# Decode keys turned in 32-by-32 blocks on VectorE, scores as two products over 64 rows

**Profiler page.** One profiled execution on the slowest core, in us unless ns is written; L12 is line 12 of the kernel. 1 busy time (PEld: TensorE's weight loads), 2 busy tenths in 40 slices (PEclk: granted clock), 3 DMA queues, 4 the chain that ended last, 5 costly groups with the idle time before them and its releaser, 6 DMA issues.

```text
span 2681.3 us, 35769 instructions
## 1 busy us (share of the span) xinstructions
PE 2560.4 (95%) x13969; PEld 2055.5 (77%) x13969; DVE 1396.2 (52%) x2235; ACT 939.4 (35%) x1837; POOL 392.6 (15%) x398
## 2 busy tenths in 40 slices
PE   7999999999999999999999899899989989999998
PEld 5788888888999999999985565565556556888897
DVE  5311124314443333344247788788878876655553
ACT  4123321112222222100115654664664666422221
POOL 1100001131100000011244203212311340100000
PEclk9999999999999999999989999999999999999999
DMA  4543334548876677674934045054152422544432
GB/s 134 163 128 110 110 100 135 146 136 220 224 202 183 181 189 198 174 205 135 244 114 92 23 109 126 5 123 104 31 120 49 90 67 83 183 141 133 134 123 93
DMA packets 401352, 352.52 MB, mean 131 GB/s; under 512 B 45121, under 2 KB 364553, under 8 KB 395001
## 3 DMA queue, kind: packets, MB, share of 16 engines
q1 hardware_dynamic: 392048, 331.61, 45.8%
q0 software_dynamic: 9136, 18.63, 2.1%
HBM read 249.71 MB, written 100.19 MB: 130 GB/s over the span
## 4 chain that ended last, share of the span: by engine, by line
PE 81%; DVE 7%; ACT 5%; issue 3%; DMA 2%; SPq 1%; POOL 1%; DVEq 0%; ACTq 0%; POOLq 0%
PE p_acc L832 14%; PE p_acc L837 14%; PE p_acc L836 14%; PE a_op L2074 5%; PE a_sb L2049 4%; PE a_sb L2050 3%; PE a_op L2071 3%; PE a_sa L2027 2%; PE a_sa L2030 2%; PE e_U L1391 2%; PE p_turn L866 2%; PE e_U L1392 2%; PE e_U L1393 2%; ACT a_e L1887 2%; PE a_sa L2028 2%
## 5 line engine op out<-in xcount | busy, mean ns | idle before, releaser
L832 PE MATMUL p_acc<-p_h_hi,p_w_hi 128*128 128x384 f32 (+1 forms) x1960 | 718.1, 366 | 1.4 <-DVE p_h_lo L662 1.4
L837 PE MATMUL p_acc<-p_h_hi,p_w_lo 128*128 128x384 f32 (+1 forms) x1920 | 687.1, 358 | 0.0
L836 PE MATMUL p_acc<-p_h_lo,p_w_hi 128*128 128x384 f32 (+1 forms) x1920 | 686.4, 358 | 0.0
L1918 DVE TENSOR_REDUCE a_nmax<-a_sa 128x1 f32<-128x1024 f32 (+7 forms) x384 | 347.0, 910 | 130.1 <-PE a_sa L2032 43.9
L1887 ACT ACTIVATE a_e<-a_sb 128x512 f32<-128x512 f32 (+3 forms) x640 | 310.6, 533 | 281.7 <-PE a_sb L2050 185.2
L832 PEld LDWEIGHTS p_acc<-p_h_hi,p_w_hi 128*128 128x128 f32 x1960 | 369.7, 189 | 35.8 <-issue 4.0
L837 PEld LDWEIGHTS p_acc<-p_h_hi,p_w_lo 128*128 128x128 f32 x1920 | 361.0, 188 | 30.5
L836 PEld LDWEIGHTS p_acc<-p_h_lo,p_w_hi 128*128 128x128 f32 x1920 | 361.8, 188 | 28.7
L2049 PE MATMUL a_sb<-a_q,a_k 128*128 128x512 f32 (+2 forms) x640 | 277.0, 436 | 21.1 <-ACT a_e L1887 18.1
L648 DVE TENSOR_TENSOR p_w_lo<-p_raw,p_w_hi 128x1024 fp32r<-128x1024 f32 x96 | 129.2, 1346 | 228.6 <-ACT p_w_hi L579 228.5
L2050 PE MATMUL a_sb<-a_q,a_k 68*128 68x512 f32 (+2 forms) x640 | 237.5, 374 | 0.0
(11 more groups left out here) (230 smaller groups left out, 3707.4 us busy)
## 6 DMA issues: line engine op xcount, KB each, us to landing
p_raw<-in_w_in SPq DMA_DIRECT2D x98, 512.0 KB, 5.4
s_k_raw<-in_cache_fox_k SPq DMA_DIRECT2D x32, 512.0 KB, 7.1
s_v_raw<-in_cache_fox_v SPq DMA_DIRECT2D x32, 512.0 KB, 6.3
s_k_raw<-in_cache_diff_k SPq DMA_DIRECT2D x32, 512.0 KB, 7.0
s_v_raw<-in_cache_diff_v SPq DMA_DIRECT2D x32, 512.0 KB, 6.4
a_q<-scratch_q_hi SPq DMA_DIRECT2D x32, 512.0 KB, 13.3
a_k<-scratch_k_hi SPq DMA_DIRECT2D x32, 512.0 KB, 15.2
e_pair<-scratch_gT SPq DMA_DIRECT2D x80, 192.0 KB, 2.7
```

The source lines that it names most:

```text
L832: nc.tensor.matmul(acc[a % 2][:, 0:n], hi, h_hi[p][:, k, at:at + n], start=(k == 0), stop=False)
L836: nc.tensor.matmul(acc[a % 2][:, 0:n], hi, h_lo[p][:, k, at:at + n], start=False, stop=False)
L837: last = nc.tensor.matmul(acc[a % 2][:, 0:n], lo, h_hi[p][:, k, at:at + n], start=False, stop=(k == DK - 1))
L1918: nc.vector.tensor_reduce(nmax[:, b % 2, c, col:col + 1], scores_of(ev[1]), axes, ALU.max, negate=True).then_inc(a_maxed, 1)
```

**Starting point.**

| What | Value |
|---|---|
| median of 3 runs | 2684.1 us (2682.94 to 2690.67) |
| the profiled execution's span | 2681.3 us |
| TensorE matmul busy, whole span | 2560.4 us (95%) |
| VectorE / ScalarE busy, whole span | 52% / 35% |
| decode units' stretch | about 603 to 1233 us |
| TensorE busy in 640:760 / 1000:1120 | 119.03 / 119.28 of 120 us, granted clock 1.00 |
| VectorE busy in the same two | 51.91 / 36.31 us |
| DMA busy share in 600:640 / 640:760 / 1000:1120 | 0.95 / 0.78 / 0.67 |
| one K load (512 KB), issue to landing | 3.9 / 7.1 / 10.8 us (min / median / max) |

**Reference program.**

```python
kf = jnp.concatenate([past_fk, fk], axis=1)      # 8 heads of 64; past: 1024 keys per sequence
s = jnp.einsum('bqhd,bkhd->bhqk', q, kf) * SCALE # + forget term, causal mask
p = jax.nn.softmax(s, axis=-1)
o = jnp.einsum('bhqk,bkhd->bqhd', p, vf)
kd = jnp.concatenate([past_dk, dk], axis=1)      # 4 heads, 2 maps of 64 each
s = jnp.einsum('bqhmd,bkhmd->bhmqk', q, kd) * SCALE # + relative bias
a = softmax(s)[:, :, 0] - lam * softmax(s)[:, :, 1]
o = jnp.einsum('bhqk,bkhe->bqhe', a, vd)
```

**Change tried.** The loads of `k_raw` put 32 keys and one head (64 numbers) on each group of 32 partitions, in 4 transfers per sequence where there was one. VectorE turns the 32-by-32 blocks from `k_raw` straight to `kT`, two instructions per sequence; event K has no TensorE part and no `turn` buffer any more. In `kT`, rows 0 to 63 belong to the first 512 keys and rows 64 to 127 to the other 512, and each feature half of 32 (`j`) has its own plane, so a score is the sum of two products over 64 rows. The queries are loaded by 8 transfers in place of 2, the new keys by 2 in place of 1.

```diff
-        k_raw = r_.sb("k_raw", [P, SEQS, KT, P])
+        k_raw = r_.sb("k_raw", [P, SEQS, 2 * KT, 2, 32])
-        kT = r_.sb("kT", [P, SEQS, PAST])
+        kT = r_.sb("kT", [P, SEQS, 2, PAST // 2])
-        q_bd, kT_new = late_s.sb("q_bd", [P, SEQS, 2, DEC_SEQ]), late_s.sb("kT_new", [P, SEQS * DEC_SEQ])
+        q_bd, kT_new = late_s.sb("q_bd", [P, 2, SEQS, 2, DEC_SEQ]), late_s.sb("kT_new", [HD, 2, SEQS * DEC_SEQ])
...
-                at(*slot(s0 + b), ("K", n, b, 0), ("K", n, b, 1))
+                at(*slot(s0 + b), ("K", n, b))
...
+    def keys_of(n, b, h, m):
+        half = cache("k", n, b)[h * 512:(h + 1) * 512, m * HD:(m + 1) * HD]
+        return half.rearrange("(t p) (j c) -> p t j c", p=32, c=32)
...
-                else:
-                    sp.wait_ge(turned, turn_at["K", n - 1, SEQS - 1, 1] + 1)
                 for b in range(SEQS):
-                    sp.dma_start(k_raw[:, b], cache("k", n, b)).then_inc(k_in[b], 16)
+                    if n:
+                        sp.wait_ge(k_turned, 2 * (SEQS * (n - 1) + b + 1))
+                    for h in range(2):
+                        for m in range(2):
+                            at = 64 * h + 32 * m
+                            sp.dma_start(k_raw[at:at + 32, b], keys_of(n, b, h, m)).then_inc(k_in[b], 16)
...
                 for m in range(2):
-                    sp.dma_start(q_bd[m * HD:(m + 1) * HD, :, m, :],
-                                 d["qT"][ft, m * HD:(m + 1) * HD, tok].rearrange("p (b t) -> p b t", b=SEQS)).then_inc(small_in, 16)
-                sp.dma_start(kT_new[:], d["kT"][ft, :, tok]).then_inc(small_in, 16)
+                    rows_m = slice(m * HD, (m + 1) * HD)
+                    for h in range(2):
+                        at = 64 * h + 32 * m
+                        for j in range(2):
+                            from_ = m * HD + j * 32
+                            sp.dma_start(q_bd[at:at + 32, j, :, m, :],
+                                         d["qT"][ft, from_:from_ + 32, tok].rearrange("p (b t) -> p b t", b=SEQS)).then_inc(small_in, 16)
+                    sp.dma_start(kT_new[32 * m:32 * m + 32], d["kT"][ft, rows_m, tok].rearrange("(j p) n -> p j n", j=2)).then_inc(small_in, 16)
...
             elif what == "K":
-                _, n, b, half = ev_
-                r = turn_at[ev_]
-                dve.wait_ge(turned, r + 1)
-                nc.vector.tensor_copy(kT[:, b, half * 512:half * 512 + 512], turn[r % 3][:]).then_inc(turn_taken, 1)
+                _, n, b = ev_
+                dve.wait_ge(k_in[b], S_K * (n + 1))
+                if n:
+                    dve.wait_ge(scored, n)
+                for j in range(2):
+                    nc.vector.transpose(kT[:, b, j, :].rearrange("p (t r) -> p t r", r=32), k_raw[:, b, :, j, :]).then_inc(k_turned, 1)
...
-            elif what == "K":
-                _, n, b, half = ev_
-                if half == 0:
-                    pe.wait_ge(k_in[b], 16 * (n + 1))
-                out = turn_slot(ev_)
-                for t in range(4):
-                    last = nc.tensor.transpose(out[:, t * P:(t + 1) * P], k_raw[:, b, half * 4 + t, :], ident[:])
-                last.then_inc(turned, 1)
...
-                for c in range(3):
+                for j in range(2):
+                    for h in range(2):
+                        half = slice(64 * h, 64 * h + 64)
+                        for b in range(SEQS):
+                            q = q_bd[half, j, b].rearrange("p m t -> p (m t)")
+                            nc.tensor.matmul(tab[b * 32:b * 32 + 32, h * 512:h * 512 + 512], q, kT[half, b, j, :],
+                                             start=(j == 0), stop=(j == 1))
+                for j in range(2):
                     for b in range(SEQS):
-                        q = q_bd[:, b].rearrange("p m t -> p (m t)")
-                        keys = kT[:, b, c * 512:(c + 1) * 512] if c < 2 else kT_new[:, b * DEC_SEQ:(b + 1) * DEC_SEQ]
-                        w = 512 if c < 2 else DEC_SEQ
-                        last = nc.tensor.matmul(tab[b * 32:b * 32 + 32, c * 512:c * 512 + w], q, keys, start=True, stop=True)
+                        q = q_bd[0:HD, j, b].rearrange("p m t -> p (m t)")
+                        last = nc.tensor.matmul(tab[b * 32:b * 32 + 32, PAST:KEYS], q, kT_new[:, j, b * DEC_SEQ:(b + 1) * DEC_SEQ],
+                                                start=(j == 0), stop=(j == 1))
                 last.then_inc(scored, 1)
```

More of the change, by code:

```diff
@@ L165, in project @@
     f_act, f_dve, lf_out, lf_stored = s.sem("f_act"), s.sem("f_dve"), s.sem("lf_out"), s.sem("lf_stored")
-    past_in, past_turned, line_made, new_in, nckS_stored = (s.sem(n) for n in (
-        "past_in", "past_turned", "line_made", "new_in", "nckS_stored"))
+    past_in, past_turned, line_made, lf_in, nckS_stored = (s.sem(n) for n in (
+        "past_in", "past_turned", "line_made", "lf_in", "nckS_stored"))
     bucket_in, rbw_made, wide_ready, wide_taken, wide_out, band_in, band_masked, band_stored = (s.sem(n) for n in (
         "bucket_in", "rbw_made", "wide_ready", "wide_taken", "wide_out", "band_in", "band_masked", "band_stored"))
-    lfT_in, cum_step, nck_stored = s.sem("lfT_in"), s.sem("cum_step"), s.sem("nck_stored")
-    k_in = [s.sem(f"k_in{b}") for b in range(SEQS)]
+    cum_step, nck_stored = s.sem("cum_step"), s.sem("nck_stored")
+    k_in, k_turned = [s.sem(f"k_in{b}") for b in range(SEQS)], s.sem("k_turned")
     small_in, v_in, sel_in, set_made = s.sem("small_in"), s.sem("v_in"), s.sem("sel_in"), s.sem("set_made")
@@ L287, in project @@
             taken_at[ev_[1:]] = n_taken[evictor(ev_[1])]
-        elif ev_[0] in ("H", "T", "K", "E") or ev_[:1] + ev_[2:] == ("F", 4):
+        elif ev_[0] in ("H", "T", "E") or ev_[:1] + ev_[2:] == ("F", 4):
             turn_at[ev_] = len(turn_at)
@@ L310, in project @@
     PASS0 = max(acc_at[a] for a in acc_at if a[0] < NT) + 1
-    S_SMALL, S_V = 16 * 11, 16 * 5
+    S_SMALL, S_V, S_K = 16 * 18, 16 * 5, 16 * 4
     def unit(n):
@@ L321, in cache @@
         src = src.rearrange("b n h m e -> b n (h m e)" if diff and name == "k" else "b n h e -> b n (h e)")
-        return src[g * SEQS + b].rearrange("(t p) n -> p t n", p=P)[:, :, ft % 4 * P:ft % 4 * P + P]
+        return src[g * SEQS + b][:, ft % 4 * P:ft % 4 * P + P]
+    def keys_of(n, b, h, m):
+        half = cache("k", n, b)[h * 512:(h + 1) * 512, m * HD:(m + 1) * HD]
+        return half.rearrange("(t p) (j c) -> p t j c", p=32, c=32)
     def x_rows(t):
@@ L410, in sync @@
                     sp.dma_start(line[b * FOX_HEADS:(b + 1) * FOX_HEADS, PAST:],
-                                 d["logfT"][:, SEQ + b * DEC_SEQ:SEQ + (b + 1) * DEC_SEQ]).then_inc(new_in, 16)
+                                 d["logfT"][:, SEQ + b * DEC_SEQ:SEQ + (b + 1) * DEC_SEQ]).then_inc(lf_in, 16)
                 sp.wait_ge(wide_out, 16)
@@ L428, in sync @@
                 sp.wait_ge(turn_taken, turn_at["F", 1, 4] + 1)
-                sp.dma_start(lfT[:], d["logfT"][:, 0:SEQ]).then_inc(lfT_in, 16)
+                sp.dma_start(lfT[:], d["logfT"][:, 0:SEQ]).then_inc(lf_in, 16)
             elif what == "C3":
@@ L491, in sync @@
                 for b in range(SEQS):
-                    sp.dma_start(v_raw[:, b], cache("v", n, b)).then_inc(v_in, 16)
+                    sp.dma_start(v_raw[:, b], cache("v", n, b).rearrange("(t p) n -> p t n", p=P)).then_inc(v_in, 16)
             elif what == "G":
@@ L710, in vector @@
                 dve.wait_ge(line_made, 1)
-                dve.wait_ge(new_in, 16 * DEC_BATCH)
+                dve.wait_ge(lf_in, 16 * DEC_BATCH)
                 nc.vector.tensor_copy(cumS[:, 0:1], line[:, 0:1]).then_inc(line_made, 1)
@@ L790, in vector @@
             elif what == "C3":
-                dve.wait_ge(lfT_in, 16)
+                dve.wait_ge(lf_in, 16 * DEC_BATCH + 16)
                 nc.vector.tensor_tensor_scan(cum[:], one[0:FOX_HEADS].to_broadcast([FOX_HEADS, SEQ]), lfT[:], 0.0,
@@ L870, in tensor @@
                 pe.wait_ge(small_in, S_SMALL * (n + 1))
-                pe.wait_ge(turn_taken, turn_at["K", n, SEQS - 1, 1] + 1)
+                pe.wait_ge(k_turned, 2 * SEQS * (n + 1))
                 if n:
                     pe.wait_ge(weighed, n)
-                for c in range(3):
+                for j in range(2):
[6 more added lines that the diff above has]
+                for j in range(2):
                     for b in range(SEQS):
-                        q = q_bd[:, b].rearrange("p m t -> p (m t)")
-                        keys = kT[:, b, c * 512:(c + 1) * 512] if c < 2 else kT_new[:, b * DEC_SEQ:(b + 1) * DEC_SEQ]
-                        w = 512 if c < 2 else DEC_SEQ
-                        last = nc.tensor.matmul(tab[b * 32:b * 32 + 32, c * 512:c * 512 + w], q, keys, start=True, stop=True)
+                        q = q_bd[0:HD, j, b].rearrange("p m t -> p (m t)")
```

(2 more changed lines are left out.)

**Forecast.** TensorE was taken to set the pace from about 603 to 1233 us. The terms -62 (turning gone), +20 (second products) and +5 (transfers) gave -37 us, so 2647 us, range 2622 to 2692.

**After the run.** The kernel now needs 0.86% less time.

The changed kernel takes 2663.4 us (2662.0 to 2663.9, 4 runs); the ratio to the kernel before is 0.9914, with a 95% interval of 0.990 to 0.9928, so about 23 us less. The profiled execution spans 2661.7 us, 19.6 us less than before.

A forecast was written before the change was run, and what follows sets the result against it.

The forecast's parts named there:

- What leaves TensorE: Decode stretch: turning cached keys (56 us) and most of 9.6 us idle leave TensorE, together about 62 us less.
- The second product of each score: Scores on TensorE, 30 us of the chain: twice as many products add 10 to 30 us, likeliest 20.
- VectorE (no effect forecast): 128 turns from SBUF replace 128 copies (82.7 us); busy less than half the time, so this moves nothing by itself.
- The transfers: Key loads in 256 B runs, 131,072 packets for 65,536: a few microseconds of late keys or weights, 5 us in all.
- the way to the other side: Full-cost packets and 19 more SyncE transfers per unit make loads late, VectorE waits; near 2705 us, chance of slower 0.19.
- The packets on the DMA engines: Key loads, 65,536 more packets: between nothing added and 35 ns each, the latter adding 143 us to 456 us of DMA work.

**Why the prediction came out on the right side, and what was mis-sized.**

The forecast was 2647 us in a range of 2622 to 2692; 2663.4 us was measured. The kernel is faster because the turning of the cached keys left TensorE, which sets the pace in the decode stretch: that alone is worth 62 us. Of these, 39 us are lost again because the new loads of keys and queries fill SyncE, and weights and stores are issued late behind them. So the side and the mechanism of the gain held, and the gain was 23 us instead of 37, because two terms were wrong in opposite directions: the transfers cost 34 us more than forecast and the second products 20 us less. That they partly cancel is luck.

**What leaves TensorE (62 us forecast): right.** Turning the cached keys took 56 us on the chain of waits and kept TensorE idle for some microseconds more. With all loads as they were and only the turns on VectorE and the 64-row products left of the change, the kernel took 2624.1 us, a ratio of 0.977 (0.9753 to 0.9788), 62 us less (its scores are not the right ones, as the loads put the keys elsewhere). A unit in which TensorE hardly waits lasts 35.06 us instead of 38.85.

**The second product of each score (20 us forecast, at least 10): about 1 us.** With twice as many matmuls of 512 columns, over 64 rows, a unit's scores last 1.96 us on the chain; with half as many over 128 rows they lasted 1.91. Eight products of 64 rows started within 0.05 us of each other, where four of 128 rows did before, and the next group followed after some 0.45 us in both kernels. So the products of the two key halves, which the kernel puts on different rows of the array, cost no time for each other. The step that failed was to take a value midway between "all overlap" and "none". The Trainium skill, in TensorEngine Tiling (Array Packing), section Tiling Modes, lists 64 by 32 as eight independent tiles, four for 128 by 32, and says that different tiles can run weight loads and matmuls in parallel. This case's trace agrees, by the eight and the four products that started together.

**VectorE (no effect forecast): right.** A turn of 512 columns from SBUF took 681 ns, the copy from PSUM 684.

**The transfers (5 us forecast): 39 us, the main error and the main cause of what is missing.** The forecast allowed a few microseconds for late keys or weights; this step failed. I weighed the packets on the DMA engines and named SyncE's extra issues only as the way to the other side, by keys that come late to VectorE; for those it waited only 4.1 us. The price is paid in SyncE's order: it issues all loads and stores one after another, was occupied for 335 of 630 us (53%) before and for 549 of 610 us (90%) after, and what TensorE needs soon comes out late behind the keys. In one place the weights were issued 26.4 us after a block of key and small loads had begun (16.4 us before the change), ScalarE waited 18.11 us for them, and TensorE stood idle for 5.46 us. That this is the way the time goes was shown by moving only the issue: with the weight loads and the stores of turned rows issued by ScalarE, and all transfers and packets of the change kept, the kernel took 2635.9 us, ratio 0.9807 (0.9782 to 0.9833), though the DMA engines were then busier (90.5% instead of 86.2%) and SyncE still occupied for 539 us. So 29 of the 39 us came back. Moving the weights alone gave 2652.5 us, since a store of rows then waited in the same order, and the same move in the kernel before changed 0.1%. By what fills SyncE: four transfers per sequence instead of one cost 14 us, runs of 256 B instead of 512 B 15 to 16 us, and seven more small transfers 9 us.

**The packets on the DMA engines.** The forecast set an added packet between nothing and 35 ns, a 256 B packet as dear as the mean one before; it cost 14 ns of one engine, so this held. The engines rose from 73% to 87% busy, and their load alone was not the limit, as they were busier still in the 2635.9 us run. They seem to have a part all the same, as SyncE's issues get longer behind other transfers (0.38 us for the first of four like ones before the change, 1.73 us for the fourth). The Trainium skill, in DMA: Bandwidth & Descriptors, section Specifications, puts the smallest transfer for line rate at 512 B. The trace agrees that shorter runs cost more per byte: by the packets' records, two of 256 B took 2 x 23 = 46 ns where one of 512 B took 31 before, about 1.5 times as long. Part of that is the split into four transfers, for 512 B packets took 35 ns when only the split was kept.

**The clock was not in the sum.** After idle gaps, such as the one of 5.46 us, the granted clock fell to its lower level (1.2 GHz), for 34.1 us of the stretch against 3.4 before. Matmuls of the projection follow each other there after 0.32 us instead of 0.17, so some 14 us are lost by an estimate from these rows. With 23 us more idle time (32.8 against 9.6) that is 37 of the 41 us between what the units save, 61 us, and the 20 us by which the stretch is shorter.

**What stays open.** Shorter runs make a transfer's issue longer (2.2 us in the median for 512 KB in 256 B runs against 1.7 us in 512 B runs). The trace speaks for waiting behind earlier transfers, and against a higher cost of the issue itself: before the change, the first of four like key transfers took 0.38 us to issue in the median and the fourth 1.73 us, and with one transfer per sequence the first of a unit took 1.15 us with 256 B runs and 1.16 with 512 B runs. No run tried the two apart. Of the 39 us, 10 did not come back with weights and row stores on ScalarE. There a further store, issued by SyncE 24.5 us after a block of key loads had begun, kept TensorE idle for 5.6 us, but no run moved it. Spreading the key transfers over four slots did not help (2671.2 us), so taking the block apart is no remedy; but SyncE then also waited 16.6 us for key buffers, and that run alone doesn't part the two.

**What to carry to other kernels.**

Before a load is cut into more and smaller transfers, add up what the issuing engine already does: its waits in the profile are its slack, and here 295 us of them shrank to 61. An issue that takes 1.7 us where a like one takes 0.4 points to transfers still being worked off before it. If the slack goes, move what the critical engine needs next (weights, stores that free a buffer) to another engine's queue, and look for the next victim of the same order after the first is gone. Matmuls over 64 rows on two halves of the array may cost little more than half as many over 128 rows (1.96 against 1.91 us per unit here).

**What the runs showed of the hardware that was not expected.**

- 32 matmul records of 64 by 32 with 512 columns and a unit's 16 small ones took 1.96 us; 16 of 128 by 32 with 8 small ones took 1.91 us.
- One issue of a 128 KB key transfer took 0.57 to 0.59 us in the median and up to 3.44 us. Transfers that are alike differed by what was issued before them: of four key transfers of 512 KB before the change, the first took 0.38 us to issue in the median, the fourth 1.73 us, and a weight load of that size 0.43 us.
- With the weights alone moved to ScalarE, one store of 576 KB landed 5.5 us after its issue with the DMA engines 88% busy over the stretch; there the lateness came before the issue, not after it.
